# The V half of a product-key expert layer: gathered rows against a coefficient matrix times the whole table

**Profile.** How to read it: one execution, slowest core, us unless ns; L and a number is a source line. 1 busy time by engine, 2 the same in 40 slices (tenths; PEclk the granted TensorE clock), 3 DMA queues, 4 the chain that set the end, 5 groups by cost and what they waited for, 6 DMA issues and landing times.

```text
span 2557.7 us, 17278 instructions
## 1 busy us (share of the span) xinstructions
PE 1810.9 (71%) x4703; PEld 899.8 (35%) x4703; DVE 1474.9 (58%) x3224; ACT 432.2 (17%) x978; POOL 1540.8 (60%) x1298
## 2 busy tenths in 40 slices
PE   6979796379988877986756565666665665666655
PEld 3567555134444433543322222222222222222222
DVE  0542329864776745679998545545555455555454
ACT  1121210142244423111111100100101000101000
POOL 0000000666656656567777777777777877777775
PEclk9856798689988988988877778777777777777777
DMA  6623043789987869988988999999999999999997
GB/s 203 210 54 87 1 148 132 263 310 363 366 303 266 275 220 411 343 321 308 318 308 315 391 354 356 346 345 355 376 357 355 341 352 355 357 357 349 346 346 284
DMA packets 266640, 757.71 MB, mean 296 GB/s; under 512 B 66687, under 2 KB 75155, under 8 KB 266560
## 3 DMA queue, kind: packets, MB, share of 16 engines
q0 software_dynamic: 184320, 671.17, 72.0%
q1 hardware_dynamic: 82248, 85.71, 10.1%
HBM read 745.97 MB, written 11.04 MB: 296 GB/s over the span
## 4 chain that ended last, share of the span: by engine, by line
POOL 37%; issue 15%; DVE 8%; PE 5%; DMA 3%; ACT 1%; POOLq 0%; DVEq 0%; ACTq 0%
POOL u_rows L693 21%; POOL v_rows L693 16%; PE ps L972 3%; DVE u_rows L1546 3%; DMA u_rows<-in_peer_u_dram,idx 3%; PE ps L952 1%; DVE mixT L1401 1%; DVE work L1490 0%; DVE work L1486 0%; DVE q_or_top L1465 0%; ACT L1048 0%; DVE q_or_top L1472 0%; DVE mixT L1466 0%; ACT diag L1232 0%; DVE q_or_top L1469 0%
## 5 line engine op out<-in xcount | busy, mean ns | idle before, releaser
L972 PE MATMUL ps<-v_rows,diag 128*128 128x512 f32 x1920 | 1104.5, 737 | 609.8 <-ACT diag L1232 554.9
L693 POOL DMA_INDIRECT u_rows<-in_peer_u_dram,idx x640 | 865.9, 1353 | 646.1 <-DVE gates L1534 451.5
L1546 DVE CUSTOM_DVE_ANT_0 u_rows<-u_rows,tok_rows 128x1024 f32<-128x1024 f32 x640 | 746.8, 1222 | 572.5 <-DMA u_rows<-in_peer_u_dram,idx 572.5
L972 PEld LDWEIGHTS ps<-v_rows,diag 128*128 128x128 f32 x1920 | 444.7, 240 | 1245.1 <-issue 766.4
L693 POOL DMA_INDIRECT v_rows<-in_peer_v_dram,idx x640 | 671.0, 1048 | 350.4 <-issue 184.3
L1225 ACT ACTIVATE gelu<-dots 128x4 f32<-128x4 f32 x160 | 32.9, 205 | 1382.5 <-DVE dots L1546 1382.5
L1564 DVE SCALAR_TENSOR_TENSOR tok_rows<-v_rows,coef,tok_rows 128x1024 f32<-128x1024 f32 x160 | 205.6, 1285 | 62.5 <-DMA v_rows<-in_peer_v_dram,idx 58.8
L1232 ACT ACTIVATE diag<-ident,coef 128x128 f32<-128x128 f32 x480 | 157.6, 391 | 236.7 <-DVE coef L1554 236.4
L753 PE MATMUL ps<-wbuf,hT 128*128 128x512 f32 x400 | 176.4, 597 | 1.4 <-DVE hT L1337 1.4
L952 PE MATMUL ps<-hT,wbuf 128*128 128x256 f32 (+1 forms) x512 | 149.2, 447 | 2.3 <-ACT hT L1204 2.3
L952 PEld LDWEIGHTS ps<-hT,wbuf 128*128 128x128 f32 x512 | 99.8, 198 | 47.1 <-issue 8.4
(11 more groups left out here) (171 smaller groups left out, 1075.1 us busy)
## 6 DMA issues: line engine op xcount, KB each, us to landing
wbuf<-in_w_in_dram SPq DMA_DIRECT2D x10, 2048.0 KB, 9.7
wbuf<-in_peer_wq_dram SPq DMA_DIRECT2D x8, 2048.0 KB, 13.8
u_rows<-in_peer_u_dram,idx POOLq DMA_INDIRECT x640, 6.2
v_rows<-in_peer_v_dram,idx POOLq DMA_INDIRECT x640, 6.1
tok_rows<-in_cache_k_dram SPq DMA_DIRECT2D x64, 128.0 KB, 3.0
wbuf<-in_w_out_dram SPq DMA_DIRECT2D x4, 2048.0 KB, 10.1
v_rows<-in_cache_v_dram SPq DMA_DIRECT2D x32, 256.0 KB, 6.0
work<-in_x_prompt_dram SPq DMA_DIRECT2D x7, 512.0 KB, 9.5
```

The costliest lines, as they stand in the source:

```text
L693: nc.gpsimd.indirect_dma_start(rows[:, half, k, :], None, table[0], bass.IndirectOffsetOnAxis(ap=idx[:, n * GRP + k:n * GRP + k + 1], axis ...
L972: ins = pe.matmul(y_ps[:, 512 * j:512 * j + 512], diag[:, half, k, :], v_rows[:, half, k, 512 * j:512 * j + 512], start=(opens and k == 0) ...
L1546: ins = v.tensor_tensor_reduce(u_rows[:, half, k, :], u_rows[:, half, k, :], tok_rows[:, t % 2, :], 1.0, 0.0, ALU.mult, ALU.add, dots[:, h ...
```

**Old kernel.**

| what | value |
|---|---|
| median of the three runs | 2564.56 us |
| the profiled execution's own time, and its span | 2559.89 us, 2557.7 us |
| TensorE / VectorE / ScalarE / GpSimd busy | 1810.9 / 1474.9 / 432.2 / 1540.8 us |
| moved by DMA | 757.71 MB, of it 671.17 MB by the gathers' queue |
| mean rate over the span | 296 GB/s |
| gathers | 640 of U rows, 640 of V rows |
| first and last instruction that makes coefficients | 478.6 and 2544.1 us |
| last `gates` (picks of the last tile made) | 1397.1 us |

**Task.**

```python
# per block of tokens: xb (tokens, 1024)
eidx = take_along_axis(cidx, pos, axis=-1)             # (t, 8, 16)
g = softmax(top_s, axis=-1)
u = take(peer_u, eidx, axis=0)                         # rows of 1024 f32
act = gelu(einsum('thkd,td->thk', u, xb))
coef = g * act
vv = take(peer_v, eidx, axis=0)                        # rows of 1024 f32
out = einsum('thk,thkd->td', coef, vv)
```

**Modification.** V of tiles 1, 2, 0 and 3 is no longer gathered. For each of these tiles a matrix of coefficients (16,384 experts x 128 tokens, sparse but stored in full) is built on chip: for each token two one-hot matrices over its 128 picks, one of which carries the coefficients, are made on VectorE, multiplied on TensorE (128x128 by 128x128), and copied out by ScalarE. For each pair of tiles the whole V table is then streamed through a ring of four 512 KB slots in 128 chunks, and every chunk is multiplied with the matrices of both tiles. The last tile (4) keeps gathers of U and V, with one buffer for each, and all four V rows are added on VectorE. The passes of the trunk are now tiles 1, 2 and then 0, 3, 4, so that the attention of the sample frames with its cached keys moves to the second pass, in two halves of its batch per pair of heads, among the heads of the prompt. The trunk's buffers and those of the dense stage share one arena, and the dense stage begins after the trunk. The order of the dense stage is: build two matrices with a group of dots after every four quads (a quad is four tokens), stream, store, and the same for the second pair; what is left of the last tile stands at the end of the order. The core of the diff:

```diff
@@ -29,13 +29,19 @@
 PICKS = PH * PK
 GRP = 4
 NGRP = PICKS // GRP
-PE_ROWS = GRP - 1
+DENSE = ((0, 1), (2, 3))
+LAST = 4
+QUADS = P // 4
+VRING = 4
+ENTRIES = NKEY + 4
+BUILD_SHARE = 4
 NEG = -3.0e38
 MASKED = -1.0e30
 NT = 1 + SEQ // P
-PASSES = [[0, 1], [2, 3, 4]]
+PASSES = [[1, 2], [0, 3, 4]]
+ORDER = [u for tiles in PASSES for u in tiles]
 TMAX = max(len(t) for t in PASSES) * P
 GATE, CONVA, KEY, VAL, QRY = 4, 3, 1, 2, 0
 BLOCKS = (GATE, CONVA, KEY, VAL, QRY)
...
@@ -72,8 +84,9 @@
         body.append(("projend", p))
         body.append(("fence", "proj", p))
         for h in range(att_units(p)):
-            if p == 0:
-                body += [("kturn", h, b) for b in range(DEC_B)]
+            if is_sample(p, h):
...
         items += [("out", p, u) for u in tiles] + [("wload", n0 + 8), ("outend", p), ("fence", "out", p)]
-        early = [("pickstep", p, u, 0, k) for u in (tiles[:1] if p == 0 else tiles)
-                 for k in range(PICK_STEPS)]
+        early = [("pickstep", p, u, 0, k) for u in tiles for k in range(PICK_STEPS)]
         for m in range(UNITS):
...
-    out.append(("ysum", NT - 1))
+    starts.append(len(items))
+    def groups(pairs):
+        out = []
+        for e, g in pairs:
+            out.append(("dots", e, g))
+            if g == NGRP - 1 and e != LAST:
+                out.append(("gelu", e))
+            if g == 1 and e:
+                out.append(("coef", e - 1))
+            if e == LAST and g:
+                out.append(("add", e, g - 1))
+        return out
+    def spread(stretch, pairs):
+        out, done, spent = [], 0, 0
+        total = sum(COST.get(it[0], 0) for it in stretch)
+        for it in stretch:
+            out.append(it)
+            spent += COST.get(it[0], 0)
+            upto = int(len(pairs) * spent / total + 1e-6)
+            out += groups(pairs[done:upto])
+            done = upto
+        assert done == len(pairs)
+        return out
+    every = [(e, g) for e in range(NT) for g in range(NGRP)]
+    second = starts[1]
+    mid = items.index(("peerload", 2)) + 1
+    early = 2 * NGRP + 6
+    out = items[:second] + spread(items[second:mid], every[:2 * NGRP]) + spread(items[mid:], every[2 * NGRP:early])
+    left = every[early:]
+    def take(n):
+        out.extend(groups(left[:n]))
+        del left[:n]
+    out.append(("peerload", 3))
+    for G, pair in enumerate(DENSE):
+        for e in pair:
+            if G:
+                while left[0] <= (e + 1, 1):
+                    take(1)
+            if e == 1 and ("coef", 1) not in out:
+                out.append(("coef", 1))
+            out += [("split", e), ("turnpicks", e)]
+            for q in range(QUADS):
+                out.append(("quad", e, q))
+                if q % BUILD_SHARE == BUILD_SHARE - 1:
+                    take(1)
+        out += [("chunk", G, i) for i in range(NKEY)]
+        out += [("xadd", G, s) for s in range(2)]
+        if G == 0:
+            while left[0] < (2, NGRP):
+                take(1)
+            out.append(("lastrows",))
+        out += [("yout", G, s) for s in range(2)]
+    while left:
+        take(1)
...
+            return part
+        coefs = dense_sb(2 * P * NKEY).rearrange("p (s t i) -> p s t i", s=2, t=P)
+        vring = dense_sb(VRING * D).rearrange("p (a d) -> p a d", a=VRING)
+        XY = 3
+        xy = dense_sb(XY * 4 * P).rearrange("p (m w t k) -> p m w t k", m=XY, w=2, t=2)
+        y_last = dense_sb(D)
+        picksT = dense_sb(2 * 3 * P).rearrange("p (s w t) -> p s w t", s=2, w=3)
...
+            def stream(n):
+                G, i = divmod(n, ENTRIES)
+                if n >= VRING:
+                    if (n - VRING) % ENTRIES >= ENTRIES - 2:
+                        sp.wait_ge(y_out[(n - VRING) % ENTRIES - (ENTRIES - 2)], 16 * G)
+                    else:
+                        sp.wait_ge(stream_used, loads_upto(n - VRING))
+                src = peer_v[0][i * P:(i + 1) * P, :] if i < NKEY else x1_dram[ORDER[DENSE[G][i - NKEY]]]
+                sp.dma_start(vring[:, n % VRING, :], src).then_inc(stream_in[n % VRING], 16)
...
+            const(nc.gpsimd.iota(iota_f[:, :], pattern=[[1, P]], base=0, channel_multiplier=0,
+                                 allow_small_or_imprecise_dtypes=True))
             assert made[0] == N_CONSTS
-            def gathers(half, n):
-                for frees, landed, rows, table in (
-                        ((dots_done,), u_in, u_rows, peer_u),
-                        ((v_used, v_added), v_in, v_rows, peer_v)):
-                    if n >= 2:
-                        for free in frees:
-                            pool.wait_ge(free, n - 1)
-                    for k in range(GRP):
-                        nc.gpsimd.indirect_dma_start(
-                            rows[:, half, k, :], None, table[0],
-                            bass.IndirectOffsetOnAxis(ap=idx[:, n * GRP + k:n * GRP + k + 1], axis=0)
-                        ).then_inc(landed[half], 16)
-            for e in range(NT):
-                pool.wait_ge(pick_done, nth(("pick", slot_in_pass[e][0], e)))
+            def gather(table, half, n):
+                for k in range(GRP):
+                    nc.gpsimd.indirect_dma_start(
+                        u_rows[:, half, k, :], None, table[0],
+                        bass.IndirectOffsetOnAxis(ap=idx[:, n * GRP + k:n * GRP + k + 1], axis=0)
+                    ).then_inc(u_in[half], 16)
+            for e, u in enumerate(ORDER):
+                pool.wait_ge(pick_done, nth(("pick", slot_in_pass[u][0], u)))
                 for g in range(NGRP):
-                    gathers(g % 2, NGRP * e + g)
+                    n = NGRP * e + g
+                    if e != LAST:
+                        if n >= 2:
+                            pool.wait_ge(dots_done, n - 1)
+                        gather(peer_u, n % 2, n)
+                    else:
+                        pool.wait_ge(dots_done, n if g else n - 1)
+                        gather(peer_u, 0, n)
+                        if g:
+                            pool.wait_ge(v_added, g)
+                        else:
+                            pool.wait_ge(dots_done, n)
+                        gather(peer_v, 1, n)
...
                                     keysT[:, m % 2, :], start=(i == 0), stop=True, skip_group_check=True)
                 ins.then_inc(score_mm, 1)
-            def add_experts(half, n, opens=False, closes=False, landed=None):
-                pe.wait_ge(diag_done, n + 1)
-                pe.wait_ge(v_in[half], landings(n) if landed is None else landed)
-                for k in range(PE_ROWS):
-                    for j in range(2):
-                        ins = pe.matmul(y_ps[:, 512 * j:512 * j + 512], diag[:, half, k, :],
-                                        v_rows[:, half, k, 512 * j:512 * j + 512], start=(opens and k == 0),
-                                        stop=(closes and k == PE_ROWS - 1), skip_group_check=True)
-                ins.then_inc(v_used, 1)
-            def landings(n):
-                return (n // 2 + 1) * 16 * GRP
-            def add(t, g):
...
+            def quad(it):
+                n = built(it)
+                if n > 4:
+                    pe.wait_ge(build_ev, n - 4)
+                b = build_bank(it)
+                for k in range(2):
+                    m = 2 * quads.index(it) + k
+                    pe.wait_ge(xy_made, m + 1)
+                    for t in range(2):
+                        o = (2 * k + t) * P
+                        ins = pe.matmul(b[:, o:o + P], xy[:, m % XY, 0, t, :], xy[:, m % XY, 1, t, :],
+                                        start=(o == 0), stop=True, skip_group_check=True)
+                    ins.then_inc(xy_used, 1)
+                pe.wait_ge(xy_used, 2 * quads.index(it) + 2)
+                pe.nop().then_inc(build_mm, 1)
+            def chunk(G, i):
+                n = ENTRIES * G + i
+                if i == 0:
+                    pe.wait_ge(build_ev, built(("quad", DENSE[G][1], QUADS - 1)))
+                    if G:
+                        pe.wait_ge(y_read, 2 * G)
+                pe.wait_ge(stream_in[n % VRING], landings(n))
+                for s in range(2):
+                    for half in range(2):
+                        ins = pe.matmul(bank(2 * s + half), coefs[:, s, :, i],
+                                        vring[:, n % VRING, 512 * half:512 * (half + 1)], start=(i == 0), stop=False,
+                                        skip_group_check=True)
+                ins.then_inc(stream_used, 1)
+            def add_x(G, s):
+                n = ENTRIES * G + NKEY + s
+                pe.wait_ge(stream_in[n % VRING], landings(n))
+                for half in range(2):
+                    ins = pe.matmul(bank(2 * s + half), ident[:, :], vring[:, n % VRING, 512 * half:512 * (half + 1)],
+                                    start=False, stop=True, skip_group_check=True)
+                ins.then_inc(stream_used, 1)
```

(169 more changed lines are left out.)

593 lines of the change are left out of this document (300 added, 293 removed).

**After the run.** Run time went up by 28.7%.

The kernel takes 3303.74 us after the change (median of four runs, 3295.38 to 3304.55) against 2566.62 us for the kernel before beside it: 1.287 times as long, 95% interval 1.283 to 1.291. I had forecast 2525 us, in a range of 2390 to 2660.

The account below looks back on a forecast made before the run. After the trunk the gathers' traffic was taken to bound the kernel. From the third tile's picks at 1050 us, picks, builds, streams, groups and the last tile summed to 2527 us; the prediction was 2525 us, range 2390 to 2660.

Parts of the forecast that it names:

- first stream: First streamed V product on TensorE: four matmuls a chunk, 1.8 us, 1.95 with ring waits, 250 us in all.
- the price of a streamed matmul: TensorE in both streams of V: each matmul was taken to cost 441 ns, four making 1.8 us.
- the cycle of the last tile: Last tile's remaining groups: four gathers issued and landed, about 8.5 us, plus dots, 5.2, make 13.7 us with single buffers.
- That the order makes engines stand: Dense stage: the order holds engines back; VectorE and gathers soon stand in the first stream, since the third build needs TensorE.
- third tile's picks made at: End of the third tile's picking: 1050 us, before about 1330, as pass one loses its stretch without sample attention.
- third build, 22 U groups, two last-tile groups: Between first stream and fourth build: build 106 us, 22 groups of U at 6.6 us 145, two last-tile groups 27.
- fourth build: Building the fourth tile's coefficient matrix, together with eight groups: 148 us.
- second stream: Streaming V for the second pair of tiles: 235 us.
- last tile after it, and the rest: After the second stream: about 20 last-tile groups at 13.7 us, 275 in all, and 5 us for the rest.
- The strongest way to a slower kernel: Streams: chunks at 2.6 us through slower strided weight loads or ring latency add some 160 us, ending at 2690 us.
- That ScalarE's store holds the last tile until the second stream ends: ScalarE's copy of the stream's result stands before the last tile's remaining GELUs, so about 20 groups come after it.
- The fall in traffic: Whole kernel: 512 of 1280 gathers go, 256 transfers of equal size are streamed, a fifth less traffic.

**Why the prediction was wrong.**

**The main cause of the outcome is the static order of the new stage, which makes the engines take turns.** With three moves in that order (ScalarE's store of the second pair behind the last tile's work, the next U gathers ahead of the V gathers, and the fourth tile's U groups under the first stream) and every operation of the change kept, the kernel took 2558.02 us, 0.997 (0.994 to 0.999) of the time before: 746 us of the change's 3303.74, where the whole slowdown is 737. The first move alone gave 320 us, the second alone 233, both 590. TensorE's time for the streams sets the price of each idle stretch: 446 and 444 us, in about 330 and 400 of which VectorE and GpSimd had next to nothing. At half that price and in the order of the change the kernel still took 2935.35 us, 1.144 times the time before. The third move was run only on top of the other two, where it gave 155 us.

**Two steps of the prediction's sum failed**, and they make 664 of the 775 us that it was short: the price of a streamed matmul, taken as 441 ns where it is 0.86 us, and the cycle of the last tile, taken as 13.7 us where it is 25.4. That the order makes engines stand was in the prediction; what the streams and the groups cost was priced too low.

The prediction's sum term by term, with what the trace of the kernel after shows (a build makes a tile's coefficient matrix, a stream multiplies V with a pair of them; times in us):

| term | forecast | measured |
|---|---|---|
| third tile's picks made at | 1050 | 1103 |
| other picks | 75 | 71 |
| first and second build | 211 | 200 |
| first stream | 250 | 446 |
| third build, 22 U groups, two last-tile groups | 278 | 303 |
| fourth build | 148 | 196 |
| second stream | 235 | 444 |
| last tile after it, and the rest | 280 | 539 |

- **The streams: the step that failed is the rate, wrong by two; the mechanism was right.** I took 441 ns for a matmul of 128x512 from the projections' line, 176.4 us for 400. That line counts two records for each f32 matmul; the program had 200, and the line of the V matmuls in the same trace counts 804 for 67 groups of six. A matmul takes 0.86 to 0.88 us, a chunk of four 3.4 us, and the streams cost 405 us more than forecast. This reading error is the largest of the terms. With half of the streamed matmuls left out and every transfer kept the kernel took 2935.35 us, so the rate was TensorE's, not that of the ring of four slots. The Trainium skill's page "FP8 and Floating Point Precision", under "TensorE Precision Notes", says that true f32 takes four passes through the array; four times 512 columns at the 2.4 GHz granted make an estimate of 0.85 us, and the trace's 0.86 agrees.
- **The strongest way to a slower kernel** was named as 2.6 us a chunk, by slower weight loads with a stride or by the ring, 2690 us. The chunks took 3.4 us, for neither reason: the strided weight loads take longer (295 ns against 193 for the projections' 77.0 us over 400), but 141 records in 60 us is no slower than the projections' cadence, and the ring lands a chunk in 3.5 us with four in flight; with half of the matmuls it kept up with 1.7 us a chunk.
- **The last tile: the step that failed is the cycle of 13.7 us.** I let the four U gathers start when the dots end and left the add out. GpSimd's order puts them behind the four V gathers, which wait for the add: 4.8 us of dots, 5.5 until the add is done and GpSimd goes on, 5.0 for four V issues, 3.7 to the last U issue and 6.3 until it has landed, 25.3 us. With the U gathers moved ahead the cycle was 17.4 us and the kernel 3071.18 us; it did not come down to 13.7, since add, V issues and V's landing are then the round trip. This term cost 259 us.
- **That ScalarE's store holds the last tile until the second stream ends was right**, and 320 us came back with the store moved last (2983.74 us). I priced it as 275 us of tail and mis-sized it by the cycle above. The Trainium skill's page "PSUM — Partial Sum Buffer", under "Engine vs sequencer instructions", says that the queues of ScalarE, VectorE and GpSimd are strictly first in, first out; both orders moved here agree: the waiting store held the GELUs behind it (320 us), and the waiting V gather the U gathers behind it (233 us).
- **The first pass, the picks and the VectorE price of a build were right** to 53, 4 and 11 us. The 290 ns for 128 columns, interpolated, were about 300 (152.8 us over 512), the 420 for 256 were 418. Third build and U groups were 25 us longer, as the U groups came at 7.8 us, not 6.6. The fourth build was 48 us longer, since its eight groups ran in the 25 us cycle.
- **The fall in traffic was forecast and worth little.** 134 MB less would be some 380 us at the 354 GB/s of the kernel before, but the mean rate fell from 296 to 189 GB/s. The kernel before ran at a DMA share of 0.97, the one after is limited by whichever engine has its turn. That the traffic alone bound the kernel before, as I took it, is not shown: its GpSimd had no idle time from 1600 to 2400 us but the 0.3 us between two issues, so issuing eight gathers in 11.9 us is a second candidate, and the DMA engines carried more elsewhere (409 GB/s).

What stays open: the way from 2558 us to a clear gain. With both of the first two moves and half of the streamed matmuls the time was 2559.21 us, there with the DMA full at 410 GB/s in the second stream. A kernel with all three moves and that cut was not tried, nor one that builds the third matrix during the first stream, nor the third move by itself.

**What to carry to other kernels.**

Count a line's records against the matmuls that the program issues before dividing: in f32 the profiles of this case count two for one, and a cadence taken per record is half of the price. A change that trades traffic for arithmetic is worth only what stays overlapped, so walk each engine's queue through the new stage and look for the entry that waits for another engine's long stretch (a store, a first matmul, a gather behind a gather); moving three such entries was worth 746 us here, more than the whole loss. Where buffers are single, write the cycle down in the issuing engine's own order.

**What the runs showed of the hardware.**

- The DMA engines carried 352 to 355 GB/s at a share of 0.96 to 0.97 over 400 us stretches with gathers of both tables, but 399 to 410 GB/s at 1.02 to 1.03 over 60 us stretches with a plain stream beside the gathers. The Trainium skill's page "Perfetto Trace Analysis", under "Roofline", calls 358 GB/s a core's share when both cores of a pair use the memory, and says that a core alone can pull more, up to about 435 GB/s by its 16 DMA engines. This kernel runs on one core, and its 410 lie between the two.
- Weight loads at a stride of 512 bytes took 295 ns against 193 ns for the contiguous ones of the projections, and cost nothing beside f32 matmuls of 512 columns, at 0.43 us a record for the strided and 0.45 for the contiguous ones.
- A stream of 512 KB transfers (154 GB/s alone) beside the last tile's groups, with one buffer for U and one for V, stretched their cycle from 25.4 to 30 us, while TensorE's cadence did not move.
